# The sliding attention's query projection by seven half-size products, rows loaded ahead of the first weights, and two tiles' weight sums behind the first attention

## The chip, the core and the metric

One core of a Trainium2 chip runs the whole program. Its engines each follow their own instruction stream and meet through semaphores: TensorE (PE) multiplies matrices and transposes, VectorE (DVE) and ScalarE (ACT) work element by element, GpSimd (POOL) does so too and issues gathers, and SyncE (SP) issues most of the transfers from memory. The metric is the device time of one execution in microseconds (us), the median of several runs.

## What is computed

A decoder trunk of two layers on 512 rows of 1024 float32 values. Each layer normalises the rows, projects them, runs two attentions side by side, projects back, and then sends every row through two of 32 experts:

```python
def reference(x, ...):
    h = x
    for layer in range(DEPTH):                       # DEPTH = 2
        hn = rmsnorm(h, attn_norm[layer])
        if layer % 2 == 0:
            h = h + even_mixer(hn, ...)              # forgetting and dilated attention
        else:
            h = h + odd_mixer(hn, ...)               # latent (MLA) and sliding-window attention
        h = h + hierarchical_moe(rmsnorm(h, ffn_norm[layer]), ...)
    return rmsnorm(h, final_norm)
```

The even layer's projection is `hn @ w_in`, six tiles of 512 columns: query, key and value of 8 heads for each of two attentions. The odd layer's projection is split into a latent part of 672 columns (384 + 256 + 32), the 512 query columns of the sliding attention, and 128 key and 128 value columns. The change concerns how the 512 query columns are computed, not what they are.

## The kernel before

**Six tiles by seven products.** Each of the even layer's six tiles is a product of a 1024 x 512 weight with the 512 transposed rows `hnT`. Both are cut into quarters, and seven products of half size are formed from quarters and sums of quarters (Strassen's scheme in Winograd's form) instead of the eight of the straight form. `quarter_products` and `quarter_products_rest` on PE issue them in the order a11·B11, a12·B21, s1·T1, s2·T2, a22·T4, a21·T3, s4·B22. A product is 2 x 4 matrix multiplications of 128 x 128 with 128 x 256, and each of these, in float32, is two MATMUL instructions. The sums of weight quarters (s1, s2, a21 in place, s4) are POOL's, four per tile, in `sum_weights`. The sums of row quarters (T1, T2, T4, T3) are DVE's, once, in `sum_rows`. ACT copies four partial products out of PSUM (`parts_out`), DVE adds the four result quarters (`quarters_out`). A tile's first product waits for the last tile's parts and quarters to be read out.

**Attention.** For each head PE computes scores, DVE masks them, ACT takes the exponential, DVE scales the probabilities by the inverse sum (`normalise`, four blocks a head), PE transposes them (L986), DVE and ACT copy the transposes out, and PE multiplies with the values. Order on PE in the even layer: tiles 0, 1, the head of 2, the first dilated scores, the rest of 2, the dilated attention, tiles 3, 4, the head of 5, the first forgetting scores, the rest of 5, the forgetting attention.

**POOL in the even layer.** In program order: tile 0's sums, position rows, tile 1's sums, a store, the sums of tiles 2, 3 and 4, each as soon as its buffers are free, then three transfers of position rows for the forgetting attention, and tile 5's sums.

**The start.** SP issues, on one queue, the first row chunk, constants, a gain, the second row chunk, the first half of tile 0's weight, the row chunks three and four, and the weight's second half. ACT squares a row chunk and takes the root, DVE normalises it, PE transposes it, ACT and DVE copy the transposes into `hnT`. ACT does so in a fixed order: chunks one and two, the transposes of both, then chunks three and four.

**The odd layer.** PE projects the four row chunks to latent rows as they come (L904, one group a chunk, then two groups of 160 columns), then runs `project_features` (L892): four groups of eight straight products of 512 columns for the sliding queries and one for the keys. The groups alternate between two PSUM banks, so a group waits only for the group before the last to be read out (`group_start`); ACT copies the upper, DVE the lower half of a group (`features_out`). In between DVE and ACT normalise the latent rows. Then come the first sliding scores, the value rows, the transposes of the latent rows and the sliding attention.

**Weights of the experts.** SP prefetches the experts' gate, up and down weights into whatever buffers are free, in a fixed order of waits and issues. Down weights of the odd layer's experts 0, 1, 2 and 6 go to D0, D1, D3 and D4, and are issued in that layer as soon as the last expert products of the layer before and the last row additions are done. `s_pj` counts PE's finished groups and products, `s_pjA` and `s_pjV` what ACT and DVE have read out.

## Time and profile before

| | |
|---|---|
| median of 3 runs | 1070.62 us (1070.09 to 1070.86) |
| the profiled execution | 1067.56 us |
| its span, first to last instruction | 1065.7 us |
| PE busy | 982.3 us, 92% of the span |
| DVE busy | 415.4 us, 39% |
| ACT busy | 230.7 us, 22% |
| POOL busy | 151.0 us, 14% |

The profile is one execution, taken by the hardware profiler. A row of a timeline gives the start of a piece of work from the span's start, its length, the engine, the line of the program, the operation with what it writes and reads, and in brackets how long the engine stood before it and what let it go on. The chain is the work that ended last, followed back from the end. Where several instructions are merged into a row, x gives their number.

### The profile page before, as it was taken

To read this page: it belongs to the slowest core of one execution; us is meant where nothing else is said; L and a number is where in the kernel's file an instruction comes from. 1 tells how busy PE (TensorE), PEld (TensorE's weight loads), DVE (VectorE), ACT (ScalarE), POOL (GpSimd) and SP (SyncE) were. 2 spreads that over 40 slices of the span, in tenths; PEclk is the share of its full clock that TensorE was granted. 3 is DMA by queue.
4 is the path that set the end of the run, shared out by engine and by line. 5 is a ranking of instruction groups with operands and counts; after the bars stand their busy time and mean duration, and the time that the engine had idled before them with its cause. 6 is when DMAs were issued, how large, how long until landed. Compare 5 with 4: busy or idle time off the path is not lost.

```text
span 1065.7 us, 13549 instructions
## 1 busy us (share of the span) xinstructions
PE 982.3 (92%) x5440; PEld 632.7 (59%) x5440; DVE 415.4 (39%) x1126; ACT 230.7 (22%) x576; POOL 151.0 (14%) x126
## 2 busy tenths in 40 slices
PE   6999999999999999999779999989998999998976
PEld 4888588864556566665434666446454666665642
DVE  4734812381263332222153329258036233222215
ACT  3213710271120000000021227247012000000002
POOL 5562203001000111111001001000101011111100
PEclk9999999999999999999989999999999999999999
DMA  9529602186349999999997220034444799999996
GB/s 338 194 92 219 168 1 102 57 331 228 128 171 342 418 421 419 420 418 419 408 383 262 79 79 1 18 130 182 162 159 174 300 419 419 419 421 418 419 400 260
DMA packets 64129, 277.01 MB, mean 260 GB/s; under 512 B 12851, under 2 KB 17443, under 8 KB 39994
## 3 DMA queue, kind: packets, MB, share of 16 engines
q1 hardware_dynamic: 53808, 257.48, 62.6%
q0 software_dynamic: 10256, 18.64, 4.9%
q8 instruction: 44, 0.72, 0.3%
q14 instruction: 21, 0.17, 0.0%
HBM read 261.94 MB, written 30.44 MB: 274 GB/s over the span
## 4 chain that ended last, share of the span: by engine, by line
PE 67%; DMA 21%; DVE 5%; issue 4%; SPq 2%; POOL 1%; ACT 0%; POOLq 0%; DVEq 0%
PE bank L919 14%; PE bank L1032 10%; PE bank L1155 10%; DMA K<-rows,small 9%; PE bank L968 6%; PE bank L1169 5%; PE bank L904 4%; DMA D<-in_moe_w_down 4%; PE bank L892 3%; DMA hnT<-in_moe_w_down 3%; PE bank L986 3%; PE bank L1002 2%; PE bank L1371 2%; PE bank L1066 1%; DMA expert_rows<-K,small 1%
## 5 line engine op out<-in xcount | busy, mean ns | idle before, releaser
L1169 PE MATMUL bank<-D,PT 128*64 128x512 f32 x416 | 102.2, 594 | 11.4 <-DMA D<-in_moe_w_down 11.4
L1937 DVE SCALAR_TENSOR_TENSOR PT<-bank,small,PT 128x256 f32<-128x256 f32 x32 | 15.5, 484 | 201.3 <-PE bank L1155 201.3
L1155 PE MATMUL bank<-W,PT 128*64 128x256 f32 x640 | 79.0, 388 | 12.1 <-DMA W<-in_moe_w_up 5.0
L1959 DVE SCALAR_TENSOR_TENSOR K<-K,small,bank 128x512 f32<-128x512 f32 x64 | 47.8, 747 | 92.0 <-PE bank L1169 91.8
L716 POOL DMA_INDIRECT expert_rows<-K,small x30 | 30.2, 1008 | 344.9 <-DVE K L1959 319.8
L1155 PE MATMUL bank<-W,cst 128*64 128x256 f32 x640 | 76.9, 379 | 0.0
L1506 ACT ACTIVATE P<-P,nm 128x128 f32<-128x128 f32 (+5 forms) x128 | 68.3, 536 | 23.5 <-DVE nm L1731 23.1
L968 PE MATMUL bank<-K,Q 128*128 128x256 f32 (+3 forms) x256 | 70.4, 416 | 2.2 <-DVE nm L1731 1.0
L1155 PEld LDWEIGHTS bank<-W,PT 128*64 128x64 f32 x640 | 52.2, 139 | 31.8 <-issue 12.7
L1169 PEld LDWEIGHTS bank<-D,PT 128*64 128x64 f32 x416 | 36.2, 137 | 56.2 <-issue 47.1
L1546 ACT ACTIVATE PT<-bank 128x256 f32<-128x256 f32 x32 | 12.3, 384 | 261.7 <-PE bank L1161 245.4
L1155 PEld LDWEIGHTS bank<-W,cst 128*64 128x64 f32 x640 | 53.5, 137 | 16.1 <-DMA W<-in_moe_w_up 0.9
L1032 PE MATMUL bank<-K,oT 128*128 128x512 f32 x128 | 58.7, 599 | 0.0
L1032 PE MATMUL bank<-Q,oT 128*128 128x512 f32 x128 | 55.4, 593 | 1.8 <-ACT oT L1522 1.0
L1144 PEld LDWEIGHTS bank<-cst,K 128*128 128x128 f32 x256 | 30.9, 193 | 42.4 <-DMA K<-rows,small 34.4
L1144 PE MATMUL bank<-cst,K 128*128 128x128 f32 x256 | 37.0, 288 | 17.2 <-DMA K<-rows,small 17.1
L711 POOL DMA_INDIRECT K<-rows,small x32 | 32.8, 1026 | 131.2 <-DVE small L1856 122.0
L1731 DVE CUSTOM_DVE_ANT_0 P<-bank,cst 128x128 f32<-128x128 f32 (+1 forms) x96 | 45.9, 489 | 13.7 <-PE bank L968 12.4
L968 PEld LDWEIGHTS bank<-K,Q 128*128 128x128 f32 x256 | 41.0, 190 | 16.0 <-DVE nm L1731 6.5
L1032 PEld LDWEIGHTS bank<-Q,oT 128*128 128x128 f32 x128 | 24.2, 190 | 31.9 <-issue 29.7
L986 PE MATMUL bank<-cst,P 128*128 128x128 f32 x296 | 38.7, 276 | 4.0 <-DVE P L1745 2.5
L1745 DVE TENSOR_SCALAR P<-P,rden 128x256 f32<-128x256 f32 (+3 forms) x128 | 41.5, 388 | 1.1
(286 smaller groups left out, 1677.9 us busy)
## 6 DMA issues: line engine op xcount, KB each, us to landing
D<-in_moe_w_down SPq DMA_DIRECT2D x48, 1024.0 KB
W<-in_moe_w_gate SPq DMA_DIRECT2D x40, 1024.0 KB
W<-in_moe_w_up SPq DMA_DIRECT2D x36, 1024.0 KB
hnT<-in_moe_w_down SPq DMA_DIRECT2D x12, 1024.0 KB, 19.7
W<-in_e_w_in SPq DMA_DIRECT2D x5, 2048.0 KB
expert_rows<-K SPq DMA_DIRECT2D x2, 4096.0 KB, 36.0
V<-in_moe_w_gate SPq DMA_DIRECT2D x6, 1024.0 KB
Q<-in_moe_w_gate SPq DMA_DIRECT2D x6, 1024.0 KB
```

The lines of the kernel that those rows point to most:

```text
L904: last = nc.tensor.matmul(b[:, at:at + width], hnT[:, k, 128 * c:128 * c + 128], w[:, k, c0:c0 + width], start=(k == 0), stop=(k == KD - 1))
L919: last = nc.tensor.matmul(out[:, 256 * m:256 * m + 256], left, right, start=start and m + k == 0, stop=k == 3, skip_group_check=True)
L968: nc.tensor.matmul(bank[b % 3][:, 0:n], Q[:, u, 128 * i:128 * i + 128], K[:, kv, k0:k0 + n], start=True, stop=True).then_inc(s_qk, 1)
L986: last = nc.tensor.transpose(bank[pt_bank[j]][:, 128 * a:128 * a + 128], P[:, u % 2, at:at + 128], ident)
L1032: last = nc.tensor.matmul(bank[g % 2][:, :], oT[:, c, k, :], w_out[half][:, k, :], start=(k == 0), stop=(k == KD - 1))
L1144: last = nc.tensor.transpose(bank[half][:, 128 * k:128 * k + 128], src.rearrange("p (x k) -> p k x", k=KD)[:, 4 * half + k, :], ident)
L1155: last = nc.tensor.matmul(bank[b][at, 0:256], XT[k // 4][:, k % 4, at], w[:, 256 * k:256 * k + 256], start=(k == 0), stop=(k == KD - 1))
L1169: last = nc.tensor.matmul(bank[5 + half][at, :], hT[:, 128 * c + 64 * a:128 * c + 64 * a + 64], d[:, col:col + 512], start=(c == 0), stop= ...
L1506: nc.scalar.activation(blk, blk, ACT.Exp, bias=nm[:, b % 8:b % 8 + 1], scale=-1.0, accum_out=den[:, b % 8:b % 8 + 1]).then_inc(s_exp, 1)
L1731: nc.vector.tensor_tensor_reduce(out=P[:, u % 2, p_col(f, i):p_col(f, i) + n], in0=bank[b % 3][:, 0:n], in1=cst[:, at + width - n:at + wid ...
L1745: nc.vector.tensor_scalar(blk, blk, rden[:, b % 8:b % 8 + 1], None, ALU.mult).then_inc(s_nrm, 1)
L1959: nc.vector.scalar_tensor_tensor(rows[:, at], rows[:, at], own[:, p:p + 1], bank[5 + half][:, :], ALU.mult, ALU.add).then_inc(s_ye, 1)
```

## The change

Three edits. First, the 512 sliding query columns become a seventh tile, `ODD = 6`, of the seven-product scheme: PE runs `even_tile(ODD)` in place of four groups of `project_features`; POOL sums the weight's quarters after the position rows and before two copies for the rotary part; DVE sums the row quarters again, two behind its copy of the third row group and two behind that of the fourth; ACT copies four parts and DVE adds four quarters. The first product waits until all six row groups are read out by both engines. The row sums take D3 and D4, the weight sums D0 and part of D1, two of the partial products the rest of D1, so the four down loads to these buffers move behind the quarter sums (`s_pjV` 34). `s_pj` counts three more from there on. Second, POOL waits for the dilated attention's last transposes (`s_tr` 4 * H) before tile 3's weight sums, and tile 4's and the position rows follow. Third, SP issues row chunks three and four ahead of the first weight half.

```diff
 def w_quarters(n):
-    w = W[n % 4][:, :].rearrange("p (k n) -> p k n", k=KD)
+    w = W[3 if n == ODD else n % 4][:, :].rearrange("p (k n) -> p k n", k=KD)
...
+def parts15(n):
+    return (D[1][:, 1024:1536], D[1][:, 1536:2048]) if n == ODD else (PT[:, 0:512], PT[:, 512:1024])
+def products_before(n):
+    return 48 if n == ODD else 7 * n
+def parts_before(n):
+    return 30 if n == ODD else 4 * n
+def quarter_weights(n):
+    return landed("W3", ("odd", 2)) if n == ODD else landed(f"W{n % 4}", ("even", n))
...
 # SP
 for c in range(C):
-    if c == 2:
-        load_first_half(0)
     sp.dma_start(h[:, c, :], x[0, 128 * c:128 * c + 128, :]).then_inc(s_x[c], 16)
...
-load_first_half(1)
+for half in range(2):
+    load_first_half(half)
...
-sp.wait_ge(s_y, 2 * NP)
-for e in (0, 1, 2):
-    load_down(1, e)
-sp.wait_ge(s_yadd, C)
-load_down(1, 6)
 sp.wait_ge(s_pj, 48)
 load_gate_up(1, 0)
-sp.wait_ge(s_pj, 52)
+sp.wait_ge(s_pj, 55)
 load_gate_up(1, 1)
-sp.wait_ge(s_pj, 62)
+sp.wait_ge(s_pjV, 34)
+for e in (0, 1, 2, 6):
+    load_down(1, e)
+sp.wait_ge(s_pj, 65)
...
 # POOL, sum_weights(n)
-pool.wait_ge(*landed(f"W{n % 4}", ("even", n)))
+pool.wait_ge(*quarter_weights(n))
...
-if n >= 2:
+if n == ODD:
+    pool.wait_ge(s_y, 2 * NP)
+elif n >= 2:
     pool.wait_ge(s_pj, 7 * (n - 1))
...
-for n in (2, 3, 4):
-    sum_weights(n)
+sum_weights(2)
+pool.wait_ge(s_tr, 4 * H)
+sum_weights(3)
+sum_weights(4)
...
 alibi_rows(2)
+sum_weights(ODD)
...
 # PE, quarter_products(n)
-before = 4 * n
+before = parts_before(n)
...
 if n:
     pe.wait_ge(s_pjA, before)
-    pe.wait_ge(s_pjV, before - 3)
+    pe.wait_ge(s_pjV, before if n == ODD else before - 3)
...
-project_features(*odd_cols(2, "W3"), 4)
+even_tile(ODD)
+group[0] += 4
+pe.wait_ge(s_pjA, 34)
 project_features(*odd_cols(3, "W0"), 1)
...
 # ACT
-features_out(Q, -0.125, H)
+parts_out(ODD, -0.125)
+group[0] += 4
...
 # DVE
-def sum_rows():
+def sum_rows(norm=0, sums=range(4)):
-    dve.wait_ge(s_ntA, C)
-    dve.wait_ge(s_ntV, C)
+    dve.wait_ge(s_ntA, C * (norm + 1))
+    dve.wait_ge(s_ntV, C * (norm + 1))
...
 for c in range(C):
     b = next_group()
     nc.vector.tensor_copy(cq_row[64:128, c, 0:512], b[64:128, :]).then_inc(s_pjV, 1)
+    if c >= 2:
+        sum_rows(1, range(2 * c - 4, 2 * c - 2))
...
-features_out(Q, -0.125, H)
+quarters_out(ODD, -0.125, Q)
+group[0] += 4
```

POOL around the dilated attention. D0, D1 and oT take the weight sums, W2, W3 and W0 are the weights of tiles 2, 3 and 4. Before:

```order
L793 TENSOR_TENSOR D1<-W2,D0 128x1024 [waits weight_quarters_summed]
L788 TENSOR_TENSOR D1<-W3 128x1024 [waits projected,loaded_W3]
L790 TENSOR_TENSOR oT<-D1,W3 128x4x256 [waits weight_quarters_summed]
L791 TENSOR_TENSOR W3<-W3 128x4x256
L793 TENSOR_TENSOR oT<-W3,oT 128x4x256 [waits weight_quarters_summed]
L788 TENSOR_TENSOR D0<-W0 128x1024 [waits projected,loaded_W0]
L790 TENSOR_TENSOR D0<-D0,W0 128x1024 [waits weight_quarters_summed]
L791 TENSOR_TENSOR W0<-W0 128x4x256
L793 TENSOR_TENSOR D1<-W0,D0 128x1024 [waits weight_quarters_summed]
L810 DMA Q<-in_const_aug 1x16x256 [waits scores_ready,forget_sums_stored]
```

After:

```order
L804 TENSOR_TENSOR D1<-W2,D0 128x1024 [waits weight_quarters_summed]
L799 TENSOR_TENSOR D1<-W3 128x1024 [waits projected,loaded_W3,probs_transposed]
L801 TENSOR_TENSOR oT<-D1,W3 128x4x256 [waits weight_quarters_summed]
L802 TENSOR_TENSOR W3<-W3 128x4x256
L804 TENSOR_TENSOR oT<-W3,oT 128x4x256 [waits weight_quarters_summed]
L799 TENSOR_TENSOR D0<-W0 128x1024 [waits projected,loaded_W0]
L801 TENSOR_TENSOR D0<-D0,W0 128x1024 [waits weight_quarters_summed]
L802 TENSOR_TENSOR W0<-W0 128x4x256
L804 TENSOR_TENSOR D1<-W0,D0 128x1024 [waits weight_quarters_summed]
L823 DMA Q<-in_const_aug 1x16x256 [waits scores_ready,forget_sums_stored]
```

The order is the same; the first sum of tile 3 has one more wait, for the dilated attention's transposes (`probs_transposed`), and everything below it stands behind that wait.

PE in the odd layer, from the third row group on (hnT the rows, oT and W the weights, D the sums). Before:

```order
L904 MATMUL bank<-oT,hnT 128x512 x16
L904 MATMUL bank<-W,hnT 128x160 x32
L892 MATMUL bank<-hnT,W 128x512 x40
L968 MATMUL bank<-K,Q 128x128
L968 MATMUL bank<-K,Q 128x256 x3
L968 MATMUL bank<-K,Q 128x128
L968 MATMUL bank<-K,Q 128x256 x3
```

After:

```order
L918 MATMUL bank<-oT,hnT 128x512 x16
L918 MATMUL bank<-W,hnT 128x160 x32
L933 MATMUL bank<-hnT,W 128x256 x16
L933 MATMUL bank<-D 128x256 x16
L933 MATMUL bank<-D,W 128x256 x16
L933 MATMUL bank<-hnT,D 128x256 x8
L906 MATMUL bank<-hnT,W 128x512 x8
L982 MATMUL bank<-K,Q 128x128
L982 MATMUL bank<-K,Q 128x256 x3
L982 MATMUL bank<-K,Q 128x128
L982 MATMUL bank<-K,Q 128x256 x3
```

32 of the 40 products of 512 columns became 56 of 256, 40 of which read sums; the key group's eight and all else kept their places. An order row counts a float32 product once, the profile counts its two instructions.

POOL at the odd layer's start (K and Q position rows, W1 the rotary weight, W3 the query weight). Before:

```order
L819 MEMSET K 64x1024 [waits expert_rows_added]
L693 DMA Q<-in_const_aug 2x4096 [waits norm_transposed,pool_order]
L694 DMA K<-in_const_aug 2x1024
L825 COPY W1<-W1 128x24x16 [waits loaded_W1]
L826 COPY W1<-W1 128x24x16
```

After:

```order
L832 MEMSET K 64x1024 [waits expert_rows_added]
L702 DMA Q<-in_const_aug 2x4096 [waits norm_transposed,pool_order]
L703 DMA K<-in_const_aug 2x1024
L799 TENSOR_TENSOR D0<-W3 128x1024 [waits down_done,loaded_W3]
L801 TENSOR_TENSOR D0<-D0,W3 128x1024 [waits weight_quarters_summed]
L802 TENSOR_TENSOR W3<-W3 128x4x256
L804 TENSOR_TENSOR D1<-W3,D0 128x1024 [waits weight_quarters_summed]
L839 COPY W1<-W1 128x24x16 [waits loaded_W1]
L840 COPY W1<-W1 128x24x16
```

The four sums stand between the position rows and the two rotary copies, with a wait for the last expert products (`down_done`) and for the query weight.

## Rows read from the trace of the kernel before

**Rows 1.** The page, part 1: engine, busy us, share, instructions

```profile
PE 982.3 (92%) x5440; PEld 632.7 (59%) x5440; DVE 415.4 (39%) x1126; ACT 230.7 (22%) x576; POOL 151.0 (14%) x126
```

**Rows 2.** The chain that ended last: start us, us, engine, line, instructions

```profile
134.95 55.45 PE bank L919 x256
...
594.51 34.35 PE bank L892 x80
```

**Rows 3.** PE's timeline, two attentions: start us, us, instruction, count, [idle before, releaser]

```profile
100.92 1.28 PE L986 MATMUL bank<-cst,P 128*128 128x128 f32 x10
...
111.81 1.31 PE L986 MATMUL bank<-cst,P 128*128 128x128 f32 x10 [1.89 <-DVE P L1745]
...
212.22 1.28 PE L986 MATMUL bank<-cst,P 128*128 128x128 f32 x10
...
221.15 1.31 PE L986 MATMUL bank<-cst,P 128*128 128x128 f32 x10
```

**Rows 4.** DVE's timeline, dilated attention: scalings of two heads

```profile
108.48 3.28 DVE L1745 TENSOR_SCALAR P<-P,rden 128x128 f32<-128x128 f32 x4
...
111.88 1.27 DVE L1745 TENSOR_SCALAR P<-P,rden 128x128 f32<-128x128 f32 x4
```

**Rows 5.** POOL's timeline: tile 4's first and last sum, position rows

```profile
101.23 2.37 POOL L788 TENSOR_TENSOR D<-W 128x1024 f32<-128x1024 f32 x1 [19.48 <-PE bank L919]
...
108.32 2.37 POOL L793 TENSOR_TENSOR D<-W,D 128x1024 f32<-128x1024 f32 x1
128.09 0.54 POOL L810 DMA_DIRECT2D Q<-in_const_aug  x1 [17.40 <-PE bank L968]
```

**Rows 6.** DVE's timeline, odd layer: row group copies, latent rows

```profile
578.99 0.69 DVE L2111 COPY K<-bank 64x512 f32<-64x512 f32 x1 [6.68 <-PE bank L904]
585.86 0.69 DVE L2111 COPY K<-bank 64x512 f32<-64x512 f32 x1 [6.17 <-PE bank L904]
...
594.55 0.49 DVE L2114 COPY K<-bank 64x320 f32<-64x320 f32 x1 [3.85 <-PE bank L904]
...
603.45 0.48 DVE L2135 SCALAR_TENSOR_TENSOR K<-K,rstd,P 128x256 f32<-128x256 f32 x1
```

**Rows 7.** DVE's timeline: the last two quarter sums of tile 4

```profile
182.19 2.81 DVE L1695 SCALAR_TENSOR_TENSOR K<-bank,D 64x512 f32<-64x512 f32 x4
```

**Rows 8.** ScalarE's timeline: the latent root

```profile
599.66 0.21 ACT L1606 ACTIVATE rstd<-ssq 128x8 f32<-128x8 f32 x1 [0.37 <-DVE ssq L2129]
```

**Rows 9.** PE's timeline: first scores of the sliding attention

```profile
629.68 3.48 PE L968 MATMUL bank<-K,Q 128*128 128x128 f32 x16 [0.83 <-ACT K L1486]
```

**Rows 10.** POOL's timeline: first rotary copy

```profile
571.95 0.50 POOL L825 COPY W<-W 128x384 f32<-128x384 f32 x1
```

**Rows 11.** DVE's timeline: a row difference of the first tile

```profile
33.34 3.37 DVE L1712 TENSOR_TENSOR D<-hnT 128x1024 f32<-128x1024 f32 x1
```

**Rows 12.** The SP queue's timeline: four loads of expert weights

```profile
565.64 2.83 SPq L490 DMA_DIRECT2D D<-in_moe_w_down  x4
```

**Rows 13.** Table by stretch, second experts: us, engines' busy us, clock, DMA share, GB/s

```profile
826.00:1041.00 215.00, 192.27 (x1440) 127.00 (x1440) 57.32 (x107) 14.63 (x32) 29.61 (x30) 0.99 0.98 401
```

**Rows 14.** ScalarE's timeline: squares of the third row chunk

```profile
14.68 1.05 ACT L1420 ACTIVATE V<-h 128x1024 f32<-128x1024 f32 x1
```

**Rows 15.** Loads of the row chunks: durations, first and last start; time to landing

```profile
L459 SPq DMA_DIRECT2D h<-in_x x4: 394/766/1729, 0.7 to 4.2; - x4
...
DMA to landing us min/median/max: 3.6/8.6/10.3
```

**Rows 16.** PE's timeline: products of the first tile

```profile
14.93 3.69 PE L919 MATMUL bank<-hnT,W 128*128 128x256 f32 x16 [0.34 <-ACT hnT L1466]
...
26.79 8.84 PE L919 MATMUL bank<-D 128*128 128x256 f32 x32 [2.97 <-DVE D L1712]
35.47 7.07 PE L919 MATMUL bank<-D,W 128*128 128x256 f32 x32
```

**Rows 17.** Table by stretch, columns as in rows 13

```profile
27.00:30.00 3.00, 3.00 (x8) 2.37 (x9) 3.00 (x1) 0.00 (x0) 2.99 (x4) 0.50 1.05 386
```

More of the change, by code:

```diff
@@ L921, in product @@
                     last.then_inc(s_pj, 1)
-                pe.wait_ge(*((s_half, 16) if n == 0 else landed(f"W{n % 4}", ("even", n))))
+                pe.wait_ge(*((s_half, 16) if n == 0 else quarter_weights(n)))
                 first()
@@ L937, in quarter_products_rest @@
                 s1, s2, s4 = S1[n % 2], S2[n % 2], S4[n % 2]
-                before = 4 * n
+                before, sums, rows = parts_before(n), 4 * n, 4 * (n == ODD)
                 if n:
                     pe.wait_ge(s_pjV, before)
-                pe.wait_ge(s_xsum, 1)
-                pe.wait_ge(s_wsum, before + 1)
+                pe.wait_ge(s_xsum, rows + 1)
+                pe.wait_ge(s_wsum, sums + 1)
                 product(bank_t, s1, T1, True)
                 pe.wait_ge(s_pjA, before + 1)
-                pe.wait_ge(s_xsum, 2)
-                pe.wait_ge(s_wsum, before + 2)
+                pe.wait_ge(s_xsum, rows + 2)
+                pe.wait_ge(s_wsum, sums + 2)
                 product(bank_r, s2, T2, False)
-                pe.wait_ge(s_xsum, 3)
+                pe.wait_ge(s_xsum, rows + 3)
                 product(bank_s, a22, T4, True)
                 pe.wait_ge(s_pjA, before + 3)
-                pe.wait_ge(s_xsum, 4)
-                pe.wait_ge(s_wsum, before + 3)
+                pe.wait_ge(s_xsum, rows + 4)
+                pe.wait_ge(s_wsum, sums + 3)
                 product(bank_r, a21, T3, False)
-                pe.wait_ge(s_wsum, before + 4)
+                pe.wait_ge(s_wsum, sums + 4)
                 product(bank_t, s4, B22, False)
@@ L1477, in next_group @@
                 g = group[0]
[L1478 removed]
+                act.wait_ge(s_pj, (18 if g < 30 else 21) + g + 1)
                 group[0] += 1
@@ L1703, in quarters_out @@
                         first_probs(between)
-            def sum_rows():
-                dve.wait_ge(s_ntA, C)
-                dve.wait_ge(s_ntV, C)
-                for n, (out, a, b) in enumerate(((T1, B12, B11), (T2, B22, T1), (T4, B21, T2), (T3, B22, B12))):
+            def sum_rows(norm=0, sums=range(4)):
+                dve.wait_ge(s_ntA, C * (norm + 1))
+                dve.wait_ge(s_ntV, C * (norm + 1))
+                for n in sums:
+                    out, a, b = ((T1, B12, B11), (T2, B22, T1), (T4, B21, T2), (T3, B22, B12))[n]
                     if n in (1, 2):
-                        dve.wait_ge(s_xsum, n)
+                        dve.wait_ge(s_xsum, 4 * norm + n)
                     nc.vector.tensor_tensor(out, a, b, ALU.subtract).then_inc(s_xsum, 1)
```

20 lines of the change are left out of this document (10 added, 10 removed).

## The prediction

> **What bounds the kernel now.** I read the page first, then the chain of work that ended last, then the timelines of the stretches that the change touches. TensorE (PE) is busy for 92% of the span [rows 1], so an edit is worth what it takes off PE's path, or nothing. In the chain the projections stand as unbroken PE work: 256 instructions of 256 columns in 55.45 us for tiles 3 and 4 and the head of tile 5, and 80 instructions of 512 columns in 34.35 us for the odd layer's feature projections [rows 2]. (A float32 product is two MATMUL instructions, so four query groups and one key group of eight products each are 80.) In the first attention PE waits for VectorE (DVE) once, 1.89 us before the transposes at 111.81 [rows 3], because four scalings of probabilities took 3.28 us there and 1.27 us for the next head [rows 4]. What ran beside the slow four is POOL's last weight sum of tile 4 [rows 5].
>
> **Two tiles' weight sums behind the attention.** POOL did tile 4's four sums from 101.23 to 110.69 [rows 5], in the middle of the dilated attention. After the change POOL waits for the last transposes of that attention before tile 3's sums, so neither tile's sums run beside it. The forgetting attention is the same code without POOL work beside it. From its first to its third transposes it takes 221.15 - 212.22 = 8.93 us, against 111.81 - 100.92 = 10.89 us here [rows 3]. The difference of 1.96 holds the wait of 1.89; I take **1.89 us gained**, all on PE's path. Bounds: nothing, if the scalings are slow for another reason; 2.0, from the two attentions.
>
> What the new place costs: tile 3 starts where the chain's 256 instructions start, and the last pair of heads still has its output products after the last transposes, so POOL starts no later than PE starts tile 3. That tile's third product is the first to need a sum, two products (2 x 16 instructions at 55.45/256 = 0.2166 us, 6.9 us) into the tile. One sum takes 2.37 us [rows 5], so the first has 4.5 us to spare, and so has each later one, as products need 3.5 us each. Tile 4's four sums follow and end some 19 us into tile 3, while tile 4 begins 24 us into it. Cost nothing; the cover is those 4.5 us. POOL's three DMA issues for the next attention's position rows, queued behind, go from 128.09 [rows 5] to about 152; their reader, that attention's scores, starts at the end of the 55.45 us, at 190.4 less the gain. The sums of tile 5 wait for PE anyway. DVE's work beside the moved sums is copies and quarter sums out of PSUM, not due for most of a tile.
>
> **The query projection by seven products.** Removed: 64 of the 80 instructions of 512 columns, 34.35 x 64/80 = 27.48 us. Added: 7 x 8 x 2 = 112 instructions of 256 columns, at the even tiles' 0.2166 us 24.26 us [rows 2]. That is 3.22 us less on PE. Against it stand two seams that the straight form does not have: its groups need only the group before the last to be read out, and PE never waited in them.
>
> First seam: the first product needs all six row groups read out. The last copies start when PE's rows end, and DVE's takes 0.49 us from 594.55 [rows 6]; PE's next work began at 594.51 in the chain [rows 2], so it now waits to about 595.1: **0.6 us lost**. Second seam: the key group needs three of DVE's four quarter sums. In tile 4 the second half of these, four instructions, took 2.81 us from 182.19 [rows 7], so the third quarter was done at 183.6, while 14 products of 16 x 0.2166 us from 134.95 [rows 2] end at 183.47. **0.2 us lost.** Inside the tile nothing waits: ScalarE must copy the first product out before PE's fourth, due at about 605.5, and has its root done by 599.87 [rows 8]; DVE's latent rows end at 603.93 [rows 6], and its first quarter sum comes after them with no one waiting. The wait for the key copies before the scores (0.83 us, [rows 9]) stays. Net **2.42 us gained**; bounds 1.6 (each seam as long as that 0.83) and 3.2 (no seam).
>
> **What feeds it.** POOL's four sums of tile 6 stand behind the position rows and before the two copies that ran at 571.95 [rows 10]. Those copies read a weight that was issued on the same queue after tile 6's and had landed, so the sums can run from about 572, four times 2.4, to 582. PE wants the first of them at 602. DVE's four row differences stand between and behind its copies of the third (578.99) and fourth (585.86) row group [rows 6]. One such difference took 3.37 us beside POOL's sums at the program's start [rows 11]. Were all four that slow, two would end at 586.4, the copy at 587.1 and two more at 593.9, still before the last copies at 594.55 [rows 6]. Nothing that PE waits for moves, so the cost is nothing; the cover is 0.2 us by this worst count and about 5 us if, as I expect, only the first meets POOL.
>
> **The four weight loads moved back.** 4 MB for the second layer's first experts were issued at 565.64 [rows 12] and now wait for the quarter sums, at about 619. In between the queue only moves what PE's progress releases, and at the 401 GB/s of the expert stage 4 MB are 10.5 us; that stage begins at 826 [rows 13]. Cost nothing. The stage is bound by its stream (DMA share 0.98) as much as by PE, but every load in it is released by PE's or DVE's progress, so an earlier start moves it as a whole.
>
> **Rows ahead of the weights at the start.** The third and fourth row chunks go ahead of the first tile's first half. They save nothing: ScalarE squares the third chunk at 14.68 with no wait for it [rows 14], directly behind its copy of the second chunk's transposes, and that order stays. The half tile now lands where the fourth chunk did, issued at 4.2 and 10.3 later [rows 15], at 14.5; PE took it up at 14.93 after a wait for ScalarE [rows 16]. Zero, with 0.4 us of slack; bounds 0 and 1 us lost, if the landing slips by more than that.
>
> **The sum.** 1.89 + 2.42 = 4.3 us. The profiled execution, 1067.56 us with a span of 1065.7, would come to 1063.3. It lies 3.1 us under the median of the runs, 1070.62, by which I set the forecast: **1066.3 us**, 0.4% faster.
>
> **A rule weighed against the rows.** An instruction of 256 columns took 0.2166 us, and one of 512 columns 34.35/80 = 0.4294, so half the width is 50.4% of the time [rows 2]. The Trainium skill, "TensorE: Matmul & The Clock Gate", section "Back-to-back issue gap", says that in a stream of weight load and matmul pairs the spacing is set by both, and gives about 81 ns at 128 columns and 131 at 512. By a straight line between them (an estimate from that page of the Trainium skill) half the width would cost about 75% of the time, and seven products would be some 30% dearer than the straight form instead of 12% cheaper. The rows of this case do not bear that out, and the sum goes by the rows; the rule speaks for the last rival below.
>
> **Rivals.**
> *The projection pays little* (16%). The attention gains its 1.9 us, but the seams, a late half tile or a stretch at the lower clock take the rest. After PE had stood for 2.97 us its granted clock was 0.50 (1.2 of 2.4 GHz) at 27 to 30 us [rows 17], and the 32 instructions from 26.79 took 8.84 us against 7.07 for the next 32: 1.77 us [rows 16]. The new seams are far shorter than 2.97, which speaks against it; that all later waits of PE shift speaks for it. 4.3 - 1.8 = 2.5 us gained: 1068.1, from 1067.3 to 1068.9.
> *More than forecast* (9%). A stretch or two at the lower clock that before has is missed: 4.3 + 1.8 = 6.1, 1064.5 and lower.
> *It does not do what it says* (9%). The scalings stay slow and the seams are at their upper bound: 1.6 us or less, 1069.0, from 1068.5 to 1072.
> *Half-width products do not run at half the time* (5%, slower). If the seven products ran at the worst pace that a row shows for such products, 8.84/32 = 0.276 us [rows 16], they would take 30.9 us; with the seams 4.2 us more than the straight form, less 1.9: 1072.9. It decides from (27.48 + 1.89 - 0.8)/112 = 0.255 us an instruction upward. For it, that row alone; against it, the even tiles [rows 2].
>
> **How the numbers follow.** Forecast case (from 3.3 to 5.3 us gained): 61%. The likeliest time is 1066.3. A range from 1064.2 to 1069.2 leaves out half of "more", most of "does not do" and the slower case, close to 2 in 10. A measurement of this kernel can tell about 0.2%, 2.1 us, from no change. Faster than that, 1068.5 or less, are the forecast, "more" and two thirds of "pays little", 0.81; slower is the last rival and a little for what I have not seen, 0.06; the rest, 0.13, lies within.
>
> **What would show it.** Right: no wait before the third transposes of the first attention, and scalings of about 1.27 us there; 112 instructions of 256 columns in about 24.3 us followed by 16 of 512, with waits of about 0.6 and 0.2 us before them; the first scores of the sliding attention 4.3 us earlier than 629.68 [rows 9]; the second expert stage as long as before. Wrong: tile 3 waiting for POOL, the first product waiting for its half tile, the last row copies late behind the row differences, or an expert stage that gives the time back.

## The result, and the profile after

The changed kernel takes **1060.87 us** (median of 5 runs, 1057.18 to 1063.16) beside 1070.09 for the kernel before (5 runs, 1068.97 to 1070.86): ratio 0.9908, 95% interval 0.9882 to 0.9934, faster by 9.2 us. Two later measurements of the same two kernels gave 0.9942 (0.9922 to 0.9963; 1061.82 beside 1069.26) and 0.9928 (0.9908 to 0.9948; 1061.54 beside 1068.99), 7.4 us each. The forecast was 1066.3, range 1064.2 to 1069.2: right in sign, too small by 3 to 5 us. The profiled execution took 1061.95 us with a span of 1060.0.

The page of the changed kernel, part 1 (answers [rows 1]), and from part 3 the queues that carry instructions (packets, MB, share):

```profile
PE 980.3 (92%) x5488; PEld 642.9 (61%) x5488; DVE 422.7 (40%) x1134; ACT 230.6 (22%) x576; POOL 162.5 (15%) x130
...
q8 instruction: 44, 0.72, 0.3%
q14 instruction: 21, 0.17, 0.0%
```

PE has 48 matmuls and 48 weight loads more. A product is two MATMUL instructions and two weight loads, so this is 24 products, 96 instructions. PE's busy time falls by 2.0 us only, where the span falls by 5.7, so most of the gain is waiting that went away. ScalarE's table loads stand at the same places of both programs and cut the span into stages. Before, the second layer's routing and its first gates are the stretch from 814.16 to 834.51; ScalarE's timelines of the two kernels show its ends (start us, us, instruction), before first:

```profile
814.16 1.28 ACT L1539 ACT_TABLE_LOAD   x1
834.51 1.28 ACT L1543 ACT_TABLE_LOAD   x1 [12.99 <-PE bank L1155]
```

```profile
812.83 1.28 ACT L1556 ACT_TABLE_LOAD   x1
828.61 1.28 ACT L1560 ACT_TABLE_LOAD   x1 [8.53 <-PE bank L1169]
```

Between these marks the stretches went, before to after: program start 49.0 to 49.5 us, both even attentions with their projections 168.64 to 166.68, the first layer's routing 15.76 to 16.55, its expert stage 205.48 to 206.67, the odd layer up to the sliding attention's first exponentials 96.12 to 94.23, **the second routing 20.35 to 15.78**, the second expert stage 207.36 to 209.35, the tail 23.9 to 22.0; the stretches left out differ by 0.6 us or less. Two of the gains are the forecast's. The largest, 4.6 us, stands in a part of the program that the change does not touch. The expert stages and the tail differ by a us or two between executions of one kernel: 209.35, 207.56 and 208.03 for the second stage in three profiles of the changed kernel.

**The attention.** PE's first and third transposes, where [rows 3] had them, and DVE's two groups of scalings of [rows 4]:

```profile
101.42 1.28 PE L1000 MATMUL bank<-cst,P 128*128 128x128 f32 x10
...
110.34 1.31 PE L1000 MATMUL bank<-cst,P 128*128 128x128 f32 x10
```

```profile
108.97 1.28 DVE L1763 TENSOR_SCALAR P<-P,rden 128x128 f32<-128x128 f32 x4
...
110.37 1.28 DVE L1763 TENSOR_SCALAR P<-P,rden 128x128 f32<-128x128 f32 x4
```

The slow group of 3.28 us is 1.28 now, and the third transposes start with no wait before them: 8.92 us after the first, where it was 10.89 and the forgetting attention had 8.93.

**The projection.** PE's timeline where [rows 2] had 80 instructions in 34.35 us, up to the first scores of [rows 9]; then POOL's sums and the copies of [rows 10]:

```profile
596.30 7.14 PE L933 MATMUL bank<-hnT,W 128*128 128x256 f32 x32 [0.68 <-DVE K L2134]
603.28 7.07 PE L933 MATMUL bank<-D 128*128 128x256 f32 x32
610.19 7.07 PE L933 MATMUL bank<-D,W 128*128 128x256 f32 x32
617.10 3.62 PE L933 MATMUL bank<-hnT,D 128*128 128x256 f32 x16
620.95 7.10 PE L906 MATMUL bank<-hnT,W 128*128 128x512 f32 x16 [0.23 <-DVE Q L1712]
628.88 3.47 PE L982 MATMUL bank<-K,Q 128*128 128x128 f32 x16 [0.83 <-ACT K L1502]
```

```profile
573.09 2.34 POOL L799 TENSOR_TENSOR D<-W 128x1024 f32<-128x1024 f32 x1
...
582.40 1.51 POOL L839 COPY W<-W 128x384 f32<-128x384 f32 x1
```

From the start of the last row copy (595.66; before 594.55) to the first scores it is 33.22 us, where it was 35.13: 1.91 us.

**The routing.** Before, the SP queue stores the last rows at 812.66, and the loads of the eighth expert's gate and up weights (h) wait until that store has landed. SP's timeline and the waiting PE, before:

```profile
812.66 0.32 SPq L506 DMA_DIRECT2D rows<-h  x1
813.02 0.44 SPq L482 DMA_DIRECT2D oT<-in_moe_w_up  x1
817.88 0.36 SPq L482 DMA_DIRECT2D h<-in_moe_w_gate  x1
```

```profile
827.69 1.16 PE L1144 MATMUL bank<-cst,K 128*128 128x128 f32 x8 [3.24 <-DMA K<-rows,small]
```

The same in the changed kernel:

```profile
811.33 0.32 SPq L516 DMA_DIRECT2D rows<-h  x1
811.69 0.43 SPq L492 DMA_DIRECT2D oT<-in_moe_w_up  x1
814.20 0.36 SPq L492 DMA_DIRECT2D h<-in_moe_w_gate  x1
```

```profile
823.27 1.16 PE L1158 MATMUL bank<-cst,K 128*128 128x128 f32 x8 [0.27 <-DMA K<-rows,small]
```

SP stands for 4.86 us behind the oT load before, for 2.51 after. The 2 MB of the h loads then still flow when the first gather of token rows is issued, and the gather lands late. In the chains of waits, before and after, that gather and PE's first gate products are:

```profile
820.89 6.75 DMA K<-rows,small
...
829.27 5.17 PE bank L1155 x32
```

```profile
819.44 3.78 DMA K<-rows,small
...
824.85 3.67 PE bank L1169 x32
```

2.97 us of the gather and 1.50 us of the products are the 4.5. The products ran partly at the lower clock after PE's wait of 3.24 us: the tables by stretch (columns as in [rows 13]) have a granted clock of 0.69 over them before and 1.00 after:

```profile
829.00:834.40 5.40, 5.13 (x33) 3.20 (x33) 1.92 (x4) 0.00 (x0) 0.00 (x0) 0.69 0.40 170
```

```profile
824.80:828.50 3.70, 3.65 (x33) 2.68 (x33) 1.70 (x3) 0.00 (x0) 0.00 (x0) 1.00 0.81 317
```

**What delays the store.** The view of the DMA queues for the stretch from 812.5 to 818.5 us of before (packets, MB, share of the 16 DMA engines; then the store: KB, us from issue to landing):

```profile
q1 hardware_dynamic: 283, 1.54, 74.0%
q8 instruction: 1, 0.02, 2.0%
...
rows<-h SPq DMA_DIRECT2D x1, 512.0 KB, 5.2
```

The same view of the changed kernel, from 811 to 816:

```profile
q1 hardware_dynamic: 243, 1.34, 81.2%
...
rows<-h SPq DMA_DIRECT2D x1, 512.0 KB, 2.9
```

A block of instructions was fetched beside the store in before (2.0% of 16 x 6 us is 1.9 us on one engine; its packet starts at 813.82), and there is no such row after. The landing of this 512 KB store is told in 16 parts. Of these 15 had landed at 815.52, and one at 817.86. All 44 packets of that queue are alike, 0.72 MB / 44 = 16 KB each. The 96 instructions that PE has more put every later block boundary elsewhere in the program; in the changed kernel the packet starts 16.3 us ahead of the routing's table load instead of 0.4 ahead. The Trainium skill, "Runtime: NRT & Kernel Launch", section "Instruction fetch mechanics", says that an engine's instructions come in blocks of 16 KiB, 256 instructions, over a DMA queue of its own, mostly hidden. The packet size agrees, and a shift of 256 instructions puts the fetch back where it was (e6, e12 and e15 below). PE did not wait for this fetch, but a store was late beside it.

### The profile page after: what moved, and what is told of

It is laid out like the page before. It is cut to its first block, busy times and chain, and to the rows that moved or that the text cites. A ratio compares the mean times of both kernels' runs of the same rounds, so it can differ in the third digit from the quotient of the medians.

```text
span 1060.0 us, 13665 instructions
## 1 busy us (share of the span) xinstructions
PE 980.3 (92%) x5488; PEld 642.9 (61%) x5488; DVE 422.7 (40%) x1134; ACT 230.6 (22%) x576; POOL 162.5 (15%) x130
## 4 chain that ended last, share of the span: by engine, by line
PE 66%; DMA 20%; DVE 6%; issue 4%; SPq 2%; POOL 1%; ACT 0%; POOLq 0%; DVEq 0%
PE bank L933 16%; PE bank L1046 10%; PE bank L1169 10%; DMA K<-rows,small 9%; PE bank L982 6%; PE bank L1183 5%; PE bank L918 4%; DMA D<-in_moe_w_down 4%; DMA hnT<-in_moe_w_down 3%; PE bank L1000 3%; PE bank L1016 2%; PE bank L1387 2%; DMA expert_rows<-K,small 1%; PE bank L1080 1%; DMA hnT<-expert_rows 1%
## 5 line engine op out<-in xcount | busy, mean ns | idle before, releaser
L1169 PEld LDWEIGHTS bank<-W,cst 128*64 128x64 f32 x640 | 55.0, 139 | 16.3 <-DMA W<-in_moe_w_up 0.7
L933 PE MATMUL bank<-D 128*128 128x256 f32 x176 | 40.9, 391 | 2.8 <-DVE D L1730 2.8
L1560 ACT ACTIVATE PT<-bank,small 128x256 f32<-128x256 f32 x32 | 15.2, 474 | 122.1 <-PE bank L1169 120.1
```

The costliest lines, as they stand in the source:

```text
L933: last = nc.tensor.matmul(out[:, 256 * m:256 * m + 256], left, right, start=start and m + k == 0, stop=k == 3, skip_group_check=True)
L1169: last = nc.tensor.matmul(bank[b][at, 0:256], XT[k // 4][:, k % 4, at], w[:, 256 * k:256 * k + 256], start=(k == 0), stop=(k == KD - 1))
```

## The experiments

In the expectations theory A is the prediction's own sum of PE's path, F the shifted instruction fetch, and the other letters are explained where they stand. Each comparison is with the kernel before, timed beside it on the same chip. The stretch of the second routing is taken between the two table loads, as above.

### Each part alone

**e1: only the rows ahead of the weights.**

```
             for c in range(C):
-                if c == 2:
-                    load_first_half(0)
...
-            load_first_half(1)
+            for half in range(2):
+                load_first_half(half)
```

> The kernel before with one edit: row chunks three and four issued ahead of the first tile's first half. Theory A (each part is worth only what it takes off TensorE's path): 0.5 us slower than before (the first product of the changed kernel began at 15.57 us instead of 14.93), so within 0.2%, and the first expert stage as long as before. Theory B (the order of the first loads also brings most of the 5 us that the prediction did not foresee): 4 us faster or more.

Measured 1068.69 beside 1068.66, ratio 0.9999 (0.9984 to 1.0013). No effect: PE's first product waits for ScalarE as in [rows 16].

**e2: only the sums of tiles 3 and 4 behind the attention.**

```
-            for n in (2, 3, 4):
-                sum_weights(n)
+            sum_weights(2)
+            pool.wait_ge(s_tr, 4 * H)
+            sum_weights(3)
+            sum_weights(4)
```

> The kernel before with one edit: the sums of tiles 3 and 4 behind the dilated attention. Theory A: 1.9 us faster, no wait of 1.89 us before the third transposes, everything else moved by that. Theory C (an earlier first attention changes how the first expert stage's gathers meet its weight loads): 4 us faster or more, with the first expert stage shorter than before.

Measured 1066.72, ratio 0.9982 (0.9966 to 0.9998): 1.9 us. The stretch of the even attentions is 166.68 us in its profile too, where e1 and before have 168.6, and the scalings take 1.27 us. That the sums' place causes the wait is shown; why DVE is slow beside POOL is not.

All ten profiles of kernels with the sums behind the attention have 166.7 us in this stretch. Of the eight without, six have 168.6 to 168.7, but e4 and e5 have 170.34. They have the same wait of 1.9 us, and behind it the granted clock fell: 0.66 from 113 to 118 us in e4, where before has 1.00 from 112 to 117. The next scores took longer by 1.7 us, in before and then in e4:

```profile
112.96 2.32 PE L968 MATMUL bank<-K,Q 128*128 128x128 f32 x8
```

```profile
113.58 4.01 PE L966 MATMUL bank<-K,Q 128*128 128x128 f32 x8
```

So the edit takes away 1.96 us and, in some executions, 1.7 us more, which the forecast did not count.

**e3: only the seven products, with their moved loads** (the rest of the change's diff, from `ODD = 6` on).

```
-            project_features(*odd_cols(2, "W3"), 4)
+            even_tile(ODD)
+            group[0] += 4
+            pe.wait_ge(s_pjA, 34)
```

> The kernel before with one edit: the seven products for the sliding queries, with the four weight loads behind them, which they need. Theory A: 1.9 to 2.4 us faster, first sliding scores that much earlier, the second expert stage as long as before. Theory D (the extra gain sits behind this edit, in the second layer's routing and expert stage): 6 us faster or more, and the stretch from the first sliding scores to the end shorter than before by 3 us or more.

Measured 1062.81, ratio 0.9943 (0.9921 to 0.9965): 5.9 us, where the projection's stretch accounts for 1.9. The second routing takes 15.41 us in it. The unforeseen gain comes with this part.

**e4: only the moved loads.**

```
-            sp.wait_ge(s_y, 2 * NP)
-            for e in (0, 1, 2):
-                load_down(1, e)
-            sp.wait_ge(s_yadd, C)
-            load_down(1, 6)
...
+            sp.wait_ge(s_pjV, 34)
+            for e in (0, 1, 2, 6):
+                load_down(1, e)
```

> The kernel before with one edit: the four down loads of the second layer's first experts issued behind the straight query projection instead of at 565 us. Theory A: no change (within 0.2%). Theory D in its form that the moved loads bring the extra gain: 3 us faster or more with TensorE's work unchanged.

Measured 1069.96, ratio 1.001 (0.9995 to 1.0026): nothing, as forecast. What gained the rest is not the loads.

### Only the place of the instruction blocks

**e5 and e10: products that are never executed,** 24 (96 instructions) and 8 (32), put into the kernel before, in the first layer's branch for further tiles, which is not taken here:

```
                     pe.wait_ge(o_["ye"], n_over * 2)
+                    for _ in range(24 if lay == 0 else 0):
+                        nc.tensor.matmul(bank[2][:, 0:128], ident, cst[:, 0:128], start=True, stop=True)
```

> The kernel before with 24 products that are never executed (they stand in a branch for further expert tiles that is not taken), as many as the seven-product tile adds to TensorE's program; no executed instruction differs. Theory F (the unforeseen gain is a shifted instruction fetch: in the kernel before, a 16 KB fetch at 813.8 us sits on one transfer engine beside the last row store of the second layer, that store lands 2.3 us late, two weight loads wait for it, the first gather queues behind them, TensorE stands 3.2 us and runs the first gates at the lower clock): about 4 us faster (3 to 5), the store landing in under 3.5 us instead of 5.2, and from the last exponential table load of routing to the first silu table load 15.5 us instead of 20.3. Rival G (the gain belongs to the seven products or the moved loads themselves): no change, 5.2 and 20 us again.

> The kernel before, with 8 products that are never executed put into the first layer's branch for further tiles: all later PE instructions lie 32 places further on, a third of the shift of the run with 24. Theory F (the loss in the second layer's routing comes from an instruction fetch beside the last row store): the fetch comes some 5 to 8 us earlier, ahead of that store's issue; the store lands within 3.4 us of it, the stretch from the exp table load to the silu table load takes 15.5 us instead of 19 to 20, and the time is 3 to 4 us under before, ratio about 0.9965. Rival L (the gain of the earlier run is special to its shift of 96, through some other fetch of the program): no change, ratio 1.000, and the stretch as long as in before.

e5: 1064.99 beside 1069.26, ratio 0.9966 (0.9948 to 0.9984). e10: 1065.3 beside 1069.52, ratio 0.996 (0.9945 to 0.9975). No work was added, removed or moved, and the kernel is 4.3 and 4.2 us faster. The fetch starts 16.9 and 9.4 us ahead of the table load, the second routing takes 15.54 and 15.84 us. The four row stores of e10 (duration, starts; time to landing):

```profile
L506 SPq DMA_DIRECT2D rows<-h x4: 320/320/336, 784.2 to 814.3; - x4
...
DMA to landing us min/median/max: 2.6/2.7/3.5
```

Before they were:

```profile
L506 SPq DMA_DIRECT2D rows<-h x4: 319/320/335, 782.5 to 812.7; - x4
...
DMA to landing us min/median/max: 2.6/3.0/5.2
```

The last of the four lands 2.9 us after its issue in e10 and 5.2 before; the 3.5 is the second one's, which takes that long in both.

That two different shifts do the same speaks against anything special in a shift of 96.

**e11: 40 such products** (160 instructions) in the kernel before.

> The kernel before with 40 products that are never executed, a shift of 160 instructions. Theory F: the fetch beside the last row store comes some 25 to 30 us earlier and the next one takes its place at about 10 us after the store, where the gathers land; the stretch of the routing takes 15.5 us and the time is 3 to 4 us under before, ratio about 0.9965. Rival L: no change, ratio 1.000. A fetch that falls on the gathers or on the first expert weights instead could give back up to 2 us of it (one fetch beside a store cost 2.2 us there): ratio 0.998.

Measured 1067.66 beside 1069.52, ratio 0.9989 (0.997 to 1.0008). The second routing takes 15.80 us, as theory F has it, yet half of the gain is gone. PE's timeline shows where, behind the jump over the longer branch:

```profile
540.65 5.77 PE L1169 MATMUL bank<-D,PT 128*64 128x512 f32 x16 [7.54 <-issue]
...
556.13 7.11 PE L904 MATMUL bank<-oT,hnT 128*128 128x512 f32 x16 [1.66 <-DVE h L2039]
```

PE stood 7.54 us for nothing that the profile shows. Some of it comes back, since the next wait, 4.53 us before, is 1.66, and the 16 instructions behind it take 7.11 us (granted clock 1.00) instead of 9.46 (0.52 in its first 5 us); from the last gate transposes to the third row group it is 41.91 us, in e10 39.65. The same section of the Trainium skill says that a taken branch whose target is not among the blocks at hand stalls its engine until the target is fetched. Two blocks were fetched there, at 538.0 and 543.58, and the branch of 96 instructions in e5 made no such stall, which fits; no run separates this cause from another.

**e6: the changed kernel with the same 40 products,** so that all is shifted by 96 + 160 = 256 instructions, one block, and the fetch should be back.

> The changed kernel with 40 products more that are never executed, in the same branch that is not taken, so that together with the 24 of the change the program after it is shifted by 256 instructions, one whole 16 KB fetch. Theory F: the fetch falls beside the last row store again, and the kernel is about 4 us slower than the changed kernel, 1064 to 1066, about 4 us faster than before. Rival G: as fast as the changed kernel, 8 us or more faster than before.

Measured 1064.5, ratio 0.9961 (0.9943 to 0.9979), 2.7 us above the changed kernel timed beside it (e8). The second routing takes 18.92 us and the fetch stands 0.5 us ahead of its table load. But the run has the stall of e11 as well (7.19 us), so its time proves nothing by itself.

**e12 and e15, e13: the shift back without the stall.** e12 has 24 products in the branch and 20 narrow warming products at the start in place of 4 wide ones (products that only keep PE busy and whose results nobody reads), 96 + 96 + 64 = 256 instructions in all. e13 has the same start and nothing in the branch. e15 is e12 once more, beside e13.

```
-            keep_busy(4)
+            for _ in range(20):
+                nc.tensor.matmul(bank_t[0:32, 0:104], ident[:, 0:32], cst[:, 0:104], start=True, stop=True)
```

> The changed kernel with the same total shift of 256 instructions as the earlier run with 40 products in the untaken branch, but made otherwise, since those 40 also made PE stand 7.19 us for nothing that the profile shows (from 533.01 to 540.20, behind the jump over them): 24 products stand in the branch and are never executed, and the four warming products at the start become 20 narrower ones of the same columns in all, 64 instructions more. Theory F (an instruction fetch beside the second layer's last row store costs the routing its time): the fetch is back beside that store, its landing takes 3.2 us or more after the routing's exp table load, the stretch from there to the silu table load is 18 to 20 us as in before and not 15.5, no wait of 7 us appears at the jump, and the time is 3 to 4 us above the changed kernel, ratio to before about 0.9975. Rival M (the earlier run was slower only by the stall at its jump): the stretch is 15.5 us and the time the changed kernel's, ratio 0.994.

> The changed kernel with only the start of the run with 20 narrow warming products: 64 instructions more, nothing in the branch, so the fetch stays away from the second layer's last row store (about 27 us ahead of it). Theory F: the routing's stretch is 15.5 us, and this is 3 to 4 us under the run that has the same start and the fetch back beside the store; against the changed kernel it gains what the start gained there, 1.7 us (the 32 instructions that took 8.6 to 8.9 us take 7.2), so about 1060 where that gives 1061.8. Rival M (where the fetch falls is worth nothing by itself): equal to the run with the 24 products in the branch.

> The kernel of e12 once more: narrow warming products and 24 products in the branch that are never executed, so that the fetch is beside the last row store. Theory F: the routing's stretch is 18 to 20 us, and the time is 3 to 4 us above the same kernel without the 24 products. Rival M: equal to it.

e12: 1062.81 beside 1067.72, ratio 0.9948 (0.9931 to 0.9965). Its second routing takes 19.15 us and no stall stands at the jump; its profile also has the 32 instructions of the first tile's sums in 7.17 us instead of 8.6, and the time alone did not tell F from M. Side by side: **e15 1062.82, ratio 0.9936 (0.9914 to 0.9959); e13 1059.96, ratio 0.9909 (0.9891 to 0.9927).** The two differ by the 24 products that no engine executes: 2.9 us. The second routing takes 19.12 and 16.38 us, 2.7 apart. The intervals overlap, so the times by themselves would not carry it; the profile shows the place. First PE's first gather wait in e15, then in e13:

```profile
824.09 1.16 PE L1158 MATMUL bank<-cst,K 128*128 128x128 f32 x8 [2.21 <-DMA K<-rows,small]
```

```profile
822.48 1.16 PE L1158 MATMUL bank<-cst,K 128*128 128x128 f32 x8 [0.56 <-DMA K<-rows,small]
```

**e8 and e16: the changed kernel again.**

> The changed kernel unchanged, timed beside these. By the parts (1.9 us attention, 1.9 us projection, 4 us shifted fetch, nothing for the row chunks) 7.8 us faster than before; if one of the parts is worth more together than alone, 9 us or more.

> The changed kernel again, for the comparison within one call: the routing's stretch 15.5 us, the 32 instructions of the first tile's sums 8.6 to 8.9 us, the time about 7 to 8 us under before. Theory F: 1.5 to 2.5 us under e15 (the fetch's 3 to 4 less the start's 1.7). Rival M: 1.7 us above it.

e8: 1061.82, ratio 0.9942 (0.9922 to 0.9963), second routing 15.45 us. e16: 1061.54, ratio 0.9928 (0.9908 to 0.9948), second routing 15.86 us. So e15 lies 1.3 us above e16, timed beside it; with intervals of 2 us and more to either side the times cannot tell that from 3 to 4. The start's 1.7 us was luck of e12's profile: the 32 instructions took 8.59 us in e13 and 10.06 in e14, which have that start, and 10.20 in e16, which has not.

Over all profiles, the second routing by where the fetch falls (relative to the table load that begins it; the store's last part likewise, in us):

| run | fetch | last part of the store | second routing |
|---|---|---|---|
| before | -0.4 | 3.7 | 20.35 |
| e1, e2, e4 | -0.4, -0.4, +1.1 | 3.2 | 17.49, 20.08, 19.47 |
| e6, e12, e15 | -0.5, -0.5, -0.5 | 3.4, 3.6, 3.2 | 18.92, 19.15, 19.12 |
| e3, after, e8, e9, e16 | -16.9 to -16.3 | 1.4 | 15.41, 15.78, 15.45, 15.64, 15.86 |
| e5, e10 | -16.9, -9.4 | 1.4 | 15.54, 15.84 |
| e11, e13, e14 | -25.9, -26.1, -25.9 | 1.4 | 15.80, 16.38, 16.33 |

The fetch goes where the count of instructions puts it: against before, 32 more bring it 9.1 us ahead, 96 bring it 16.5, 160 bring it 25.5, and 256 put it back. Seven profiles with the fetch beside the store have 17.5 to 20.4 us, mean 19.2; ten without have 15.4 to 16.4, mean 15.8: 3.4 us. (e7 below, whose loads were moved, is not counted.) In the two of 16.3 to 16.4 the next block came 8 us behind the table load, among the gathers; in e11 15 us behind it.

### Gather or loads

**e7: before, with the h loads behind the first gather** (e7's SP waits for the gather first, so a late store cannot bring the two together).

```
-                load_gate_up(lay, 7)
                 sp.wait_ge(s_g[0], 16 * (GATHERS[0] * lay + 1))
+                load_gate_up(lay, 7)
```

> The kernel before with one line moved: SyncE waits for the first gather of expert rows before it issues the two weight loads that stood ahead of it. The fetch stays where it is. Theory F in its middle step (it is these loads ahead of the gather that cost): the first gather of the second layer lands in under 4 us instead of 6.8, the first gates run in 3.7 us, and the kernel is 3 to 4 us faster, perhaps 1 us more from the first layer. Rival H (the expert stage is bound by its stream of weights, so loads issued later are paid back later): no change or up to 2 us slower, though the gather is early.

Measured 1071.27, ratio 1.0017 (1.0001 to 1.0033). The second routing takes 15.41 us with the fetch still beside the store, so it is the collision with the h loads that held the gather. But SP issues these loads 11.2 us behind the oT load, where it was 4.86:

```profile
815.08 0.44 SPq L482 DMA_DIRECT2D oT<-in_moe_w_up  x1
826.32 0.36 SPq L482 DMA_DIRECT2D h<-in_moe_w_gate  x1
```

and the expert stages grow to 208.44 and 210.69 us, from 205.48 and 207.36 in before; both are longer than in any other profile (205.4 to 207.7 and 207.3 to 209.7). A gather that comes early at the loads' cost is paid back; where the fetch has moved, both come early, and the stages keep their length.

### A version with a shorter first seam, and what that seam is worth

**e9: the changed kernel, the odd tile's first product waiting for five of the six row groups; e14: the same with e13's start.**

```
-                    pe.wait_ge(s_pjA, before)
-                    pe.wait_ge(s_pjV, before if n == ODD else before - 3)
+                    pe.wait_ge(s_pjA, before - (n == ODD))
+                    pe.wait_ge(s_pjV, before - 1 if n == ODD else before - 3)
...
+                    pe.wait_ge(s_pjA, before)
```

> The changed kernel, but the odd tile's first product waits for five of the six row groups to be copied out instead of all six; the third product, which writes the other buffer, waits for the sixth. Theory A (the stretch is PE's work plus two seams): the wait of 0.68 us before the 112 instructions goes, and the sliding attention's first scores start 32.5 us after the last row copy starts instead of 33.2; the kernel comes out 0.6 us under the changed kernel (about 1061.2 where that gives 1061.8), too little to be told by the times alone. Rival K (VectorE's chain of latent rows and quarter sums sets the end of the tile): the wait comes back before the key group, 0.23 us becomes 0.8 or more, and the first scores stay at 33.2 us.

> The changed kernel with the narrow warming products and with the odd tile's first product waiting for five row groups. If both gains stand: 1.7 us from the start and 0.9 us from the seam, 2.6 us under the changed kernel, about 1059.2 where that gives 1061.8, and the fetch stays away from the store. If the start's gain was luck of one run, 0.9 us only.

e9: 1059.28 beside 1069.52, ratio 0.9906 (0.9877 to 0.9934). PE's first odd product follows the rows without a wait, and the second seam stays as it was:

```profile
593.66 7.07 PE L933 MATMUL bank<-hnT,W 128*128 128x256 f32 x32
...
618.24 7.11 PE L906 MATMUL bank<-hnT,W 128*128 128x512 f32 x16 [0.23 <-DVE Q L1713]
626.17 1.11 PE L983 MATMUL bank<-K,Q 128*128 128x128 f32 x5 [0.83 <-ACT K L1503]
```

From the last row copy (593.87) to the scores it is 32.30 us instead of 33.22: the seam was worth 0.92, and theory A holds against K. (The same stretch is 35.13 us in every profile with the straight projection, and 33.22 or 33.23 in every other one with the seven products but e14, which has e9's edit and 32.3.) e14: 1060.18, ratio 0.9917 (0.99 to 0.9934), 1.4 us under e16 and level with e13. That either is faster than the changed kernel is likely from the trace (0.9 us) and not shown by the times.

## Why the prediction was wrong, and where it was right

- **What bounds the kernel: too narrow.** "An edit is worth what it takes off PE's path, or nothing" held for what the edits do. It left out that the edits also lengthen PE's program, and that the program itself travels over the DMA engines.
- **Two tiles' sums behind the attention: right.** 1.89 forecast; the chain has tile 3 start at 133.48 where it was 134.95, with the attention 0.5 us later to begin, so 1.97, and the stretch of the even attentions shrank by 1.96; e2 measured 1.9. That the wait can also bring the lower clock, 1.7 us more in e4 and e5, was not in the bounds. Nothing waited for POOL: the sums ran from 131.06 to 149.8, and the position rows came at 149.76, as said.
- **The seven products: right in kind, 2.42 became 1.91.** Four terms were each a little short, counted from the start of the last row copy: the first product 0.64 us behind it (0.55 forecast), the 112 instructions 24.42 (24.26), the second seam 0.23 (0.2), and from the key group to the scores 7.93 (7.69: I had charged the 16 instructions at 16/80 of the unbroken stretch, 6.87, and behind a stall they take 7.1). Together 0.5. e9 shows what the first seam costs in full: without the wait the first product starts 0.21 us ahead of that copy (593.66 against 593.87), so the seam is 0.85, where I had 0.6 from the chain, which dates a group from the end of the one ahead.
- **What feeds it: right.** POOL's four sums ended at 582.4 against a forecast of 582, the row differences were 2.71, 1.41, 1.23 and 1.22 us, only the first beside POOL at length. The two copies of [rows 10] took 1.5 us beside DVE's, and no one waited.
- **Moved loads: right, nothing** (e4). **Rows ahead: right, nothing** (e1), but the slack of 0.4 us was used up: in four of the ten profiles with the rows ahead (e6, e8, e9 and e12) the first product waits for its half tile, for 0.39 to 1.04 us, where it otherwise waits 0.34 for ScalarE. The prediction has that among its signs of being wrong; it stays within its bound of 1 us.
- **The step that failed** is "every load in it is released by PE's or DVE's progress, so an earlier start moves it as a whole". Two loads of the second layer, for its eighth expert, are released by a row store's landing, and when that comes late they meet the gather that feeds the first gates. What made the store late is a fetch of instructions whose place follows the length of PE's program, so it did not move with the rest. The trace of before had it: SP standing 4.86 us at 813.02, a store of 5.2 us beside 2.6 to 3.5 for its fellows, a wait of 3.24 us of PE for the gather, and 1.5 us more of the lower clock behind it. The prediction used none of these rows, since the change does not touch that line. The sum lacked this one term. It measured 3.4 us by the stretches; by the times 1.3 (e16 against e15), 2.9 (e13 against e15), 4.2 (e10) and 4.3 us (e5).
- **The sum then closes:** 1.96 + 1.91 + 3.4 = 7.3 us, against 7.4, 7.4 and 9.2 measured; that first 9.2 exceeds it by 1.9, inside its interval (0.9882 to 0.9934 is 12.6 to 7.1 us).
- **The rivals.** "More than forecast" had the right direction and a price of 6.1, with a stretch of the lower clock missed as its reason. One such stretch was indeed missed, the gates of 5.17 us that became 3.67, but as the smaller part of a wait that went. "Half-width products" is out: 24.4/112 = 0.218 us an instruction. Where the Trainium skill, "TensorE: Matmul & The Clock Gate", section "Back-to-back issue gap", has about 81 ns at 128 columns and 131 at 512, these rows differ, and they decided.

What stays open: how the fetch makes the store late. Whether the fetch and the late part were on the same DMA engine, packet by packet, was not separated from a delay at memory, and in e4 the packet began only 2.6 us behind the store's issue and took 0.95 us, no more than fetches elsewhere in that run (median 1.04), yet the store took 4.7; and the first layer's routing, with 15.6 to 16.9 us, had no fetch beside its store in any run, so the term is shown at one place only.

## What to carry to other kernels

A longer or shorter program moves every later instruction fetch, so an edit can change a DMA-bound stretch that it does not touch. Before pricing an edit, look for one transfer that takes much longer than its fellows of the same line, ask what shared the DMA engines with it, and ask whether the edit will shift that. To learn whether a gain belongs to the edit, shift the old program by instructions that are never executed, and keep them few, since a jump over them can stall.

## What the runs showed that I had not expected

With one fetch of 16 KB beside it, 1.96 us on the DMA engines, one of the 16 parts of a 512 KB store landed 2.3 us behind the others, and through one wait of SP that cost the whole kernel 3.4 us by the stretches, 0.3% of it. 32 instructions that are never executed made the kernel before 4.2 us faster (ratio 0.996), about as much as the change's two intended gains together (3.9). And a jump over a branch of 160 unexecuted instructions and what stood in it stopped PE for 7.2 to 7.5 us, twice.
